# The last four experts' down rows in column blocks of 1024, 512, 256 and 256, the final gains spread by TensorE, and the round count read earlier

## What was changed

The last quad's down pieces hold other columns: the first four pieces hold columns 0 to 1023 (two pieces for each half of the hidden rows, two experts each), the next two columns 1024 to 1535, one piece columns 1536 to 2047 of one half of the hidden rows, and the last slot is filled by two DMAs of 256 columns each. The work behind them goes in five blocks, 512, 512, 512, 256 and 256 columns. The gains are loaded to one partition, spread to 128 by four products with a row of ones, and copied to `gfb` by VectorE; TensorE's wait for this load stands ahead of the first down product. `gfb`'s DMA keeps its place in the queue. VectorE and SyncE read `nround` ahead of the last quad's end and of the stores, and the end stands in both branches. In the setup, two additions of squares are moved behind the last scaling of `hT`.

```diff
@@ -61,7 +61,9 @@
 ESLOT = [4, 5, 6, 7, 1, 0, 2, 3]
 NB = D // F
 TT_ = [(0, P), (P, P), (TP, NS * TS)]
+LAST = [(0, F), (F, F), (2 * F, F), (3 * F, F // 2), (3 * F + F // 2, F // 2)]
 XUSES = 18
+RUSES = EQ * XUSES + 8
 BIG = 1e30
 
 
...
@@ -571,20 +573,32 @@
                     sp.wait_ge(ex_used, PIECES * it + c - NSLOT_C + 1)
                     ex_piece(i, c, it)
 
+            def down_rows(e, h0, h1, a, b):
+                return w_down[h0:h1, :, a:b].rearrange("h (k e p) n -> e p h k n", k=2, e=2)[e, :, :, :, :]
+
             def ex_last_quad(it):
                 for c in range(PIECES):
                     sp.wait_ge(ex_used, PIECES * it + c - NSLOT_C + 1)
+                    s, _ = ring_place(c, it)
+                    dst = arena[:, experts_at + s * BIGSLOT:experts_at + (s + 1) * BIGSLOT]
                     if c < 4 * QUAD:
                         ex_piece(EQ - 1, c, it)
+                    elif c < 5 * QUAD:
+                        h0 = NE - QUAD + 2 * (c % 2)
+                        src = down_rows(c // 2 % 2, h0, h0 + 2, 0, 2 * F)
+                        sp.dma_start(dst.rearrange("p (h k n) -> p h k n", h=2, k=2), src).then_inc(ex_in[s], 16)
+                    elif c < 5 * QUAD + 3:
+                        at = 2 * F if c < 5 * QUAD + 2 else 3 * F
+                        src = down_rows(c % 2, NE - QUAD, NE, at, at + F)
+                        sp.dma_start(dst.rearrange("p (h k n) -> p h k n", h=4, k=2), src).then_inc(ex_in[s], 16)
                     else:
-                        s, _ = ring_place(c, it)
-                        n, e = (c - 4 * QUAD) // 2, c % 2
-                        dst = arena[:, experts_at + s * BIGSLOT:experts_at + (s + 1) * BIGSLOT].rearrange("p (h k n) -> p h k n", h=4, k=2)
-                        src = w_down[NE - QUAD:NE, :, n * F:(n + 1) * F].rearrange("h (k e p) n -> e p h k n", k=2, e=2)[e, :, :, :, :]
-                        sp.dma_start(dst, src).then_inc(ex_in[s], 16)
+                        for b, arrived in enumerate((sem("early_in"), ex_in[s])):
+                            src = down_rows(1, NE - QUAD, NE, 3 * F + b * F // 2, 3 * F + (b + 1) * F // 2)
+                            half = dst[:, b * BIGSLOT // 2:(b + 1) * BIGSLOT // 2]
+                            sp.dma_start(half.rearrange("p (h k n) -> p h k n", h=4, k=2), src).then_inc(arrived, 16)
                     if c == 4 * QUAD + 3:
                         sp.wait_ge(ex_used, PIECES * it + 4 * QUAD)
-                        sp.dma_start(gfb, gfin).then_inc(gfin_in, 16)
+                        sp.dma_start(gfb[0:1, :], gfin[0:1, :]).then_inc(gfin_in, 16)
 
             def rows(t, a, b):
                 t0, nt = TT_[t]
...
@@ -646,10 +660,10 @@
             with sp.Fori(1, EQ - 1) as i:
                 ex_quad(i, i)
             ex_last_quad(EQ - 1)
-            store_rows(0, out_y)
             sp.wait_ge(named["routed"], 1)
             r = sp.value_load(nround[0:1, 0:1], min_val=1, max_val=ROUNDS)
             with sp.If(r > 1):
+                store_rows(0, out_y)
                 with sp.Fori(1, r) as rd:
                     sp.wait_ge(out_y, 96)
                     with sp.Fori(0, EQ - 1) as i:
@@ -1008,16 +1023,21 @@
                         last = mm(XB[b][:, k * P:(k + 1) * P], x1[:, t, kt * P:(kt + 1) * P], pick[:, t, :], start=t == 0, stop=t == 2)
                 last.then_inc(x_full[b], 1)
 
-            def combine(n):
+            def combine(at, n_):
 
                 for t, (t0, nt) in enumerate(TT_):
                     b = claim()
-                    mm(XB[b][0:nt, :], gT[:, t0:t0 + nt], yp[:, n * F:(n + 1) * F], start=True, stop=True).then_inc(x_full[b], 1)
+                    mm(XB[b][0:nt, 0:n_], gT[:, t0:t0 + nt], yp[:, at:at + n_], start=True, stop=True).then_inc(x_full[b], 1)
 
             def piece_in(c, it):
                 s, loads = ring_place(c, it)
                 pe.wait_ge(ex_in[s], 16 * loads)
                 return arena[:, experts_at + s * BIGSLOT:experts_at + (s + 1) * BIGSLOT]
+
+            def half_slot(b, it):
+                s, _ = ring_place(5 * QUAD + 3, it)
+                at = experts_at + s * BIGSLOT + b * BIGSLOT // 2
+                return arena[:, at:at + BIGSLOT // 2].rearrange("p (h k n) -> p h k n", h=4, k=2)
 
             def rows_in(c, it):
 
...
@@ -1090,21 +1110,7 @@
                 pe.wait_ge(named["hhT_done"], it + 1)
                 if again:
                     pe.wait_ge(named["d_free"], it)
-                if last_quad:
-                    pe.wait_ge(named["gT_done"], it + 1)
-                    for n in range(NB):
-                        for k in range(4):
-                            if k % 2 == 0:
-                                w = piece_in(4 * QUAD + 2 * n + k // 2, it).rearrange("p (h k n) -> p h k n", h=4, k=2)
-                            for h in range(QUAD):
-                                last = mm(DB[n][h * CAP:(h + 1) * CAP, :], hhT[:, 2 * (k % 2) + k // 2, h * CAP:(h + 1) * CAP], w[:, h, k % 2, :],
-                                          start=k == 0, stop=k == 3)
-                            if k % 2 == 1:
-                                last.then_inc(ex_used, 1)
-                        pe.wait_ge(named["yp_part"], NB * rd + n + 1)
-                        combine(n)
-                    return
-                for k in range(2):
+                for k in range(0 if last_quad else 2):
                     w = [piece_in(4 * QUAD + QUAD * k + h, it).rearrange("p (j n) -> p j n", j=2) for h in range(QUAD)]
                     for j in range(2):
                         for n in range(NB):
@@ -1113,9 +1119,45 @@
                                           start=k + j == 0, stop=k + j == 2)
                                 if j == 1 and n == NB - 1:
                                     last.then_inc(ex_used, 1)
+                if last_quad:
+                    pe.wait_ge(named["gT_done"], it + 1)
+                    pe.wait_ge(gfin_in, 16 * (rd + 1))
+                    for n in range(NB):
+                        b = claim()
+                        mm(XB[b][:, :], ones[0:1, :], gfb[0:1, n * F:(n + 1) * F], start=True, stop=True).then_inc(x_full[b], 1)
+
+                    def by_expert(c, n_h):
+                        return piece_in(c, it).rearrange("p (h k n) -> p h k n", h=n_h, k=2)
+
+                    for i, (at, n_) in enumerate(LAST):
+                        for e in range(2):
+                            if i < 2:
+                                w2 = [by_expert(4 * QUAD + 2 * e + g, 2) for g in range(2)]
+                            elif i == 2:
+                                w = by_expert(5 * QUAD + e, 4)
+                            elif i > 2:
+                                if e == 0:
+                                    w = by_expert(5 * QUAD + 2, 4)[:, :, :, at - 3 * F:at - 3 * F + n_]
+                                else:
+                                    if i == 3:
+                                        pe.wait_ge(sem("early_in"), 16 * (rd + 2))
+                                    else:
+                                        piece_in(5 * QUAD + 3, it)
+                                    w = half_slot(i - 3, it)
+                            o = DB[at // F][:, at % F:at % F + n_]
+                            for k in range(2):
+                                for h in range(QUAD):
+                                    rows = w2[h // 2][:, h % 2, k, at:at + n_] if i < 2 else w[:, h, k, :]
+                                    last = mm(o[h * CAP:(h + 1) * CAP, :], hhT[:, 2 * k + e, h * CAP:(h + 1) * CAP], rows, start=e + k == 0, stop=e + k == 2)
+                        last.then_inc(sem("block_done"), 1)
+                        pe.wait_ge(named["yp_part"], len(LAST) * rd + i + 1)
+                        combine(at, n_)
+                    b = claim()
+                    pe.nop().then_inc(x_full[b], 1)
+                    pe.nop().then_inc(ex_used, 2 * QUAD)
 
             def round_of_experts(rd):
-                half, at = EQ * XUSES // 2 * rd, EQ * rd
+                half, at = RUSES // 2 * rd, EQ * rd
                 use.base(half)
                 experts(at, True, True, False, not first(rd))
                 with pe.Fori(1, EQ - 1) as i:
...
@@ -1355,12 +1397,12 @@
                 A(gT, XB[b][:, 0:T], ACT.Copy).then_inc(named["gT_done"], 1).then_inc(x_free[b], 1)
                 if rd is not None:
                     A(unread, eps[:, 0:1], ACT.Sqrt)
-                    for m in range(NB):
-                        act.wait_ge(ex_used, PIECES * it + 4 * QUAD + 2 * m + 2)
-                        A(yp[:, m * F:(m + 1) * F], DB[m][:, :], ACT.Copy).then_inc(named["yp_part"], 1)
+                    for i, (at, n_) in enumerate(LAST):
+                        act.wait_ge(sem("block_done"), len(LAST) * rd + i + 1)
+                        A(yp[:, at:at + n_], DB[at // F][:, at % F:at % F + n_], ACT.Copy).then_inc(named["yp_part"], 1)
```

(106 more changed lines are left out.)

## What the kernel has to compute

```python
x = x + concat([y_a, y_b]) @ w_out                       # mixing layer
h = rmsnorm(x, norm_ffn_g)
# per token: top-1 of 4 groups, top-2 of its 8 experts, gates
for each expert e:                                       # w_gate, w_up (2048, 512), w_down (512, 2048)
    y_e = (silu(h_e @ w_gate[e]) * (h_e @ w_up[e])) @ w_down[e]
x = x + sum over experts of gate * y_e
y = x * rsqrt(mean(x * x) + 1e-6) * norm_final_g         # over the 2048 columns
```

## The kernel as it stood

| what | value |
|---|---|
| median of 3 runs | 1889.58 us (1888.24 to 1889.68) |
| the profiled execution's own time | 1887.94 us |
| its span | 1886.2 us |
| TensorE (PE) busy | 1553.1 us, 82% |
| VectorE (DVE) busy | 624.1 us, 33% |
| ScalarE (ACT) busy | 274.7 us, 15% |
| DMA rate in most of the last 19 of 40 slices | 428 or 429 GB/s |
| DMA of `w_down`, `w_gate`, `w_up` | 2048 KB each issue, 21.0, 20.6 and 20.3 us from issue to landing |
| chain that ended last | PE 57%, DMA 34%, DVE 5% |

### One profiled run, no edit

One profiled execution on the slowest core, in us unless ns is written; L12 is line 12 of the kernel. 1 busy time (PEld: TensorE's weight loads), 2 busy tenths in 40 slices (PEclk: granted clock), 3 DMA queues, 4 the chain that ended last, 5 costly groups with the idle time before them and its releaser, 6 DMA issues.

```text
span 1886.2 us, 24655 instructions
## 1 busy us (share of the span) xinstructions
PE 1553.1 (82%) x8958; PEld 894.7 (47%) x8958; DVE 624.1 (33%) x1260; ACT 274.7 (15%) x592; POOL 63.9 (3%) x95
## 2 busy tenths in 40 slices
PE   7999999999999999999996675756757667576664
PEld 4676767676767676766662231222312223122111
DVE  6746565656565656420031010110102101020014
ACT  2222222222222222210012000000000000000002
POOL 1000000000000000000000000000000000000000
PEclk9999999999999999999998787878878788787878
DMA  7323232323232323175389999999999999999996
GB/s 285 113 92 110 93 110 91 110 91 110 93 110 91 109 94 110 68 274 237 134 362 428 428 428 428 429 428 428 429 428 428 428 428 428 428 428 428 429 407 252
DMA packets 71905, 510.35 MB, mean 271 GB/s; under 512 B 20497, under 2 KB 23697, under 8 KB 37809
## 3 DMA queue, kind: packets, MB, share of 16 engines
q1 hardware_dynamic: 71808, 509.60, 66.9%
q0 software_dynamic: 48, 0.12, 0.0%
HBM read 499.87 MB, written 9.82 MB: 270 GB/s over the span
## 4 chain that ended last, share of the span: by engine, by line
PE 57%; DMA 34%; DVE 5%; issue 1%; SPq 1%; ACT 1%; DVEq 0%; ACTq 0%
PE ps_PJ L717 23%; DMA arena<-w_up 22%; DMA arena<-w_down 12%; PE ps_C L1061 8%; PE ps_PJ L915 7%; DVE arena L1414 5%; SPq L556 1%; PE ps_C L1112 1%; PE ps_SB L1112 1%; PE ps_YB L1112 1%; PE ps_RT L890 1%; PE ps_C L785 1%; PE ps_RT L1112 1%; ACT arena L1144 1%; PE ps_SB L754 1%
## 5 line engine op out<-in xcount | busy, mean ns | idle before, releaser
L717 PE MATMUL ps_PJ<-arena 128*128 128x320 f32 x1792 | 539.0, 436 | 0.0
L1061 PE MATMUL ps_C<-arena 128*32 128x512 f32 x2048 | 284.9, 719 | 179.9 <-DMA arena<-w_gate 113.1
L717 PEld LDWEIGHTS ps_PJ<-arena 128*128 128x128 f32 x1792 | 323.3, 190 | 122.5 <-issue 20.7
L1414 DVE TENSOR_TENSOR arena<-arena,ps_PJ 128x512 f32<-128x512 f32 (+2 forms) x112 | 73.5, 656 | 613.1 <-PE ps_PJ L1015 493.4
L1061 PEld LDWEIGHTS ps_C<-arena 128*32 128x32 f32 x2048 | 79.4, 130 | 378.6 <-issue 376.2
L1414 DVE TENSOR_TENSOR arena<-arena 128x320 f32<-128x320 f32 (+11 forms) x310 | 161.6, 521 | 63.8 <-ACTq L418 25.6
L1144 ACT ACTIVATE arena<-ps_C 128x128 f32<-128x128 f32 (+3 forms) x68 | 27.4, 404 | 919.1 <-PE ps_C L1061 532.2
L915 PE MATMUL ps_PJ<-arena 128*128 128x320 f32 x512 | 142.5, 433 | 1.0 <-DVEq L418 1.0
L1144 ACT ACTIVATE arena<-arena 128x320 f32<-128x320 f32 (+11 forms) x206 | 97.8, 475 | 268.5 <-DVEq L418 88.1
L915 PEld LDWEIGHTS ps_PJ<-arena 128*128 128x128 f32 x512 | 95.5, 190 | 40.7 <-issue 4.0
L1414 DVE TENSOR_TENSOR arena<-ps_PJ,arena 128x512 f32<-128x512 f32 x32 | 22.1, 691 | 257.7 <-PE ps_PJ L1008 257.6
(11 more groups left out here) (182 smaller groups left out, 1186.8 us busy)
## 6 DMA issues: line engine op xcount, KB each, us to landing
arena<-w_down SPq DMA_DIRECT2D x64, 2048.0 KB, 21.0
arena<-w_gate SPq DMA_DIRECT2D x61, 2048.0 KB, 20.6
arena<-w_up SPq DMA_DIRECT2D x61, 2048.0 KB, 20.3
arena<-win SPq DMA_DIRECT2D x59, 1024.0 KB, 4.8
arena<-w_out SPq DMA_DIRECT2D x16, 1024.0 KB, 6.9
arena<-w_gate SPq DMA_DIRECT2D x6, 1024.0 KB, 7.9
arena<-xT SPq DMA_DIRECT2D x8, 640.0 KB, 7.3
arena<-s_ret SPq DMA_DIRECT2D x8, 512.0 KB, 3.8
```

The costliest lines, as they stand in the source:

```text
L717: last = mm(pj(j)[:, 0:T], wt[j % NSLOT][:, kt, :], hT[:, kt, :], start=kt == 0, stop=kt == KT - 1)
L1061: last = mm((GB, UB)[u][h * CAP:(h + 1) * CAP, :], xg[:, kt, h * CAP:(h + 1) * CAP], w[h](k), start=kt == 0, stop=kt == KT - 1)
L1414: ins = build(*args)
```

## On the chip

New time over old: 1.0017, so close to no change.

The changed kernel takes 1892.40 us (median of 20 runs, 1891.23 to 1893.17) against 1888.92 us (20 runs, 1887.43 to 1890.74). The ratio is 1.0017 with a 95% interval of 1.001 to 1.0024: slower by 3.5 us. The profiled execution took 1892.63 us, with a span of 1890.8 us.

What follows compares the result with a forecast made beforehand. TensorE, held until the gains land, was to bound the end instead of DMA: reduction 5.3 us late, less a quarter in the close and 0.5 in the setup, summed as 4.3 us slower. Forecast 1893.9 us, range 1887.5 to 1897.5.

Steps and rivals of the forecast that it cites:

- That the bound passes from DMA to TensorE: Last quad: DMA bound the end before; now TensorE starts only after the gains and is behind, reduction 5.3 us late.
- the megabyte saved in the queue: DMA queue of the last quad: 1 MB less of gains takes out 2.7 us, off the path once TensorE is behind.
- The period of a 512 block: Last quad's 512-column blocks: 3.64 us of products, 0.8 for the copy, 3.0 for the combine, 7.5 us each.
- from the first 256 block to the reduction: End of last quad: first 256 block about 4.3 us, second 1.9 + 0.6 + 3.6 from products to last square.
- When the gains land: Last quad's queue: gains stay behind the fourth down piece, so TensorE's products wait until 1839.8.
- the time of the piece: Last quad's queue: the fourth down piece was put at 1839.7.
- The way to a time not slower: Gains land well ahead of fourth piece, spreading hides, reduction at 1870.5, total 1887 us; chances 0.14 faster, 0.30 same.
- What the spreading costs: TensorE ahead of the first down block: four spreading products, about 5.1 us with the low clock after idle time.
- the first block at the full clock: First down block after the spreading: 3.64 us of products, as for any block of 512.
- the forecast reduction, near 1878: End of last quad: the reduction of the squares starts near 1878, 5.3 us late.
- The setup: Start of kernel: gives back up to 0.86 us that TensorE waited for VectorE; 0.5 taken.
- The end behind the reduction: Close of kernel: a quarter of a us less; early reading of the round count changes nothing, since stores are in flight.

## Looking back

### Why the prediction was right on the whole, and where steps of it missed

Times such as 1836.20 are us from the start of the profiled span. The reduction is VectorE's sum of the squares, behind which only the root, the scaling and the stores come; it started at 1872.67 before and at 1878.68 in the changed kernel.

**The main cause.** TensorE now waits for the final gains and spreads them by four products before it may touch the first down block. That alone costs 7.1 us: with the gains written to all partitions by one DMA again, all else as changed, the kernel took 1885.33 us instead of 1892.40. It splits in two. Products of one row left TensorE at 1.2 GHz: with the same products made over 128 rows the kernel took 1888.71 us, 3.7 us less. The rest is the wait: with the products over 128 rows but no wait for the gains (another row in their place) it took 1884.78 us, 3.9 us less again. Each of these kernels' ratios to the kernel before has an interval of up to 1.9 us either way, and by the ratios the wait is 3.0 us and not 3.9. The signs are sure: no single run of the changed kernel (1891.23 us and more), of the one over 128 rows (1888.27 to 1889.32) and of the one without the wait (up to 1886.22) overlaps another's. The column blocks added nothing that can be measured, and the moved additions in the setup together with the round count read earlier gave 3.2 us back: alone in the kernel before, these two took it from 1888.61 to 1885.40 us. The balance, 7.1 less 3.2, is 3.9 us, against 3.5 measured; the intervals are wider than the difference. That of the 3.2 us alone goes from 0.6 to 4.2.

**That the bound passes from DMA to TensorE: right.** The prediction said that the megabyte saved in the queue would lie off the path once TensorE was behind. In the changed kernel no down block of the last four experts waits for its weights, while before the third waited 3.19 us and the last 2.85. The period of a 512 block was put at 7.5 us and is 7.5 us; from the first 256 block to the reduction it had 10.6 us, and 10.7 were measured.

**When the gains land: wrong by 3.6 us.** The prediction had them stay behind the fourth down piece, at 1839.8. They were there at 1836.20, although they were issued behind it, and the piece itself landed near 1838.9 (issued at 1814.8, 24.1 us to landing): the time of the piece was 0.8 us off, the order was wrong. The Trainium skill, "DMA: Bandwidth & Descriptors", in the passage on HWDGE ordering, says that a copy is split over up to 16 rings and that completion is not in the order of issue. The trace agrees: the later copy was complete 2.7 us ahead of the earlier one. The way to a time not slower that the prediction named, an early landing of this row, thus came in part. It was not enough: TensorE was idle from 1833.0 until then, and the spreading and the first block behind it ran at the low clock.

**What the spreading costs: under-sized.** The prediction gave 5.1 us to the four products, with the clock rising in the course of them, and took the first block at the full clock, 3.64 us. They took 7.1 us (1836.20 to 1843.29) and 5.87 us. The granted clock stayed at 0.50 for all of the one-row products and until about 1847.8, 4.5 us into the block; with the same products over 128 rows it rose during them, at about 1840.7, and the first block took 3.64 us. The step that failed is the assumption that a busy TensorE gets its clock back whatever it computes. It cost 4.2 us in the sum, and the early landing hid it with 3.6, so the forecast reduction, near 1878, met the measured 1878.68 by two errors of opposite sign.

**The setup: under-sized.** Half a microsecond was taken for the additions moved behind the last scaling; the gain is 1.1 us at the end of the first projection (20.3 against 21.4 us) and 1.0 us where the first experts' products begin (957.23 against 958.23), as TensorE is busy nearly all the time in between. All six further kernels with the moved additions have 1.1 to 1.3 us there. In the experts TensorE waits for DMA and the difference is no longer a fixed one: at the last gate products, which a DMA lets go, it is 0.7 us (1798.98 against 1799.69).

**The end behind the reduction: wrong.** The prediction had a quarter of a microsecond less and nothing from the round count, as the stores are in flight. It shrank by 1.4 us, 13.5 to 12.1. In the profiles of five further kernels with the early reading it was 11.8 to 12.1 us. With the reading put back late, and all else as changed, it was 12.65 us, and the kernel took 1892.67 us against 1892.40, which the interval can't tell apart. So the early reading is worth some 0.5 us by the profile; what the other 0.9 us come from is open.

**What the prediction did not see in the column blocks.** It treated their shape as neutral but for the sums. With the gains by DMA, the kernel with the column blocks and the one without them stand level (1885.33 and 1885.40 us). The narrow last blocks are meant for an end that waits for its last piece. The wide first block takes that away. With the gains by DMA its second half can't start before four pieces are in, at 1839.08, where before the first block ran through from 1832.86 to 1837.94; so the second block begins at 1846.25 instead of 1841.73, and TensorE, not the DMA, sets the end. Splitting the last block in two then adds a round of copy, combine and addition: from the second block to the reduction five blocks take 25.7 us, four blocks 24.5.

In all, the forecast was 4.3 us slower, though its own terms, 5.3 us less a quarter and less 0.5, make 4.55. The two profiled spans differ by 4.6 us: the reduction came 0.7 us after the forecast 1878, from which the half microsecond for the setup was still to be taken off, and the end was 1.2 us shorter than thought. So this near hit is a balance of misses. The medians differ by 3.5 us, since the profiled execution of before was 1.0 us below its median and that of the changed kernel 0.2 above.

### What to carry to other kernels

Work that is moved to an engine with idle time is free only where its data are there when the idle time begins: these four products, made over 128 rows, cost nothing at 1831.7 us and 3.9 us when they waited for a late row, ahead of work that was ready. It follows, though no run here did it, that what waits for a late operand belongs behind the work that does not need it. Narrowing the last blocks cost 1.2 us in the trace where nothing waited for their data; that it pays where the last wait is for them was not run. Check that a wider first block has not made the computing engine the one that is late.

### What the runs showed of the hardware that was not expected

TensorE at 1.2 GHz that made only products of one row by 512 columns stayed at 1.2 GHz for 7.1 us, though the profile has it busy all that time, and for 4.5 us of the work behind it. Two further kernels with the same one-row products took the same 7.16 us for them, and 6.35 and 6.45 us for the 32 matmuls behind, which take 3.64 at the high clock. The same products over 128 rows came with the clock back at 2.4 GHz before their end, in both kernels that made them so (6.06 and 5.41 us). The Trainium skill, "TensorE: Matmul & The Clock Gate", Part 1, says that the gate is set "based on how busy the PE has been recently". The changed kernel and the one with 128 rows both have TensorE busy through the products, yet the clock differs; all that differs in their programs is the rows that the products run over, with weights of zero in all rows but the first.

A DMA of one 8 KB row, issued on the queue at 1828.41, 8.4 us after the issue of the last of four DMAs of 2 MB had ended, let its waiter go at 1836.20. That last one landed near 1838.9, 2.7 us later.
